# A fused conformer and sparse-attention step on one core: the attention values are turned by VectorE in 32x32 blocks instead of by TensorE

## The chip, the cores and the metric

The kernel runs on 1 core of a Trainium2 chip. The metric is the device time of one execution, in microseconds (us). The kernel before has a median of 2068.45 us over 3 runs (2067.57 to 2069.44).

## The reference, cut to what matters

One layer of a streaming encoder on 256 prompt tokens and 64 sample tokens (T = 320 columns in the kernel), all in float32. One projection of the normalised input gives convolution inputs, queries, keys, values, indexer vectors and gates:

```
h = _rms_norm(x, g_mix)
z = h @ w_in
a, b, q, k, v, qi, ki, wi, ga, gb = jnp.split(z, SPLIT_POINTS, axis=-1)
...
s = jnp.einsum('qhd,qkhd->qhk', q, kg) * (HEAD_DIM ** -0.5)
p = jax.nn.softmax(s, axis=-1)
o = jnp.einsum('qhk,qkhd->qhd', p, vg)
```

There are 16 heads of 128 channels. The values `v` are used twice: they are an output by themselves (`v_p` for the prompt, `v_s` for the sample, token by head by channel), and they are the right factor of the attention product, which wants them with the token on the partition. The projection leaves them the other way round, with the channel on the partition.

## The kernel before

All big products are done as three float32r matmuls each (high times high, high times low, low times high, lines 584 to 586). The work is cut into units. A unit takes 4 weight tiles of 128 rows by 256 columns: SyncE (SP) loads them by one DMA into one of 4 slots of `w_raw` (line 379), ScalarE (ACT) rounds them to `w_hi` (`high_half`, line 950), VectorE (DVE) subtracts to get `w_lo` (`low_half`, line 1308), and TensorE (PE) runs 24 matmuls of 320 columns, 12 for bank 0 and then 12 for bank 1 of a set. At step u, ACT and DVE prepare unit u+2. ACT may overwrite a `w_hi` slot when PE has finished the unit 4 before; SP may refill a `w_raw` slot when DVE has made the `w_lo` of the unit 4 before. Each engine works through its own list in order.

The stage W_HEAD has 8 passes, one for each pair of heads, with 12 units each: 4 for the queries (banks M0 and M1), 4 for the keys (M2, M3), 4 for the values (M0, M1 again). During pass i, the attention of pair i-1 is woven between the units by the list HEAD_STEPS: "scores 0" after unit 1, "scores 1" after unit 2, "values" after unit 3, "probs 0" after unit 5, "out 0" after unit 6, "probs 1" after unit 7, "out 1" after unit 8. The attention of the last pair is woven into the first pass of the next stage, W_MERGE; there "probs 0" and "out 0" come together after unit 5.

DVE also carries the depthwise convolution in this stage: up to three multiply-adds a step (line 1561), at steps 9 and 10 the block transpositions of cached and new keys (lines 1610, 1617), and at step 11 three instructions that store a finished channel group (lines 1565, 1567) and add it to `c_sum` (line 1571).

The keys already go the way of 32x32 blocks: DVE transposes them within 32x32 blocks into `k_blocks`, and SP stores each of the 4 block rows by 4 DMAs in runs of 128 bytes (`store_keys`, lines 413 and 414), one block row behind each of the weight loads 5 to 8. The values go another way: ACT copies M0 and M1 to `vT` (line 1020), which lets PE begin the next pass's queries in these banks; in the step "values" PE transposes `vT` by six 128x128 transpositions (lines 750 and 754), ACT copies the result to `v_tok` (lines 1107 and 1110), and GpSimd (POOL) stores `v_tok` to the outputs (lines 520 and 522). "out 0" and "out 1" multiply by `v_tok` (lines 776, 777, 780).

Of the kernel before, what the change touches and what calls it, by code (L numbers as in the profile page):

```python
# [66 lines left out]
def chunk_causal_conformer_kernel(nc, a, o):  # L67
# [53 lines left out]
    for ph, per_act, per_dve, per_grp in ((W_KI, 3, 0, 1), (W_QI, 2, 0, 1), (W_CONV, 2, 2, 2), (W_HEAD, 6, 0, 3),  # L121
                                          (W_MERGE, 4, 4, 4), (W_OUT, 0, 4, 2), (W_UPA, 0, 4, 2), (W_DNA, 0, 2, 1),
                                          (W_UPB, 0, 4, 2), (W_DNB, 0, 2, 1)):
        ACT_EV[ph], DVE_EV[ph], GROUPS[ph] = (act_n, per_act), (dve_n, per_dve), (grp_n, per_grp)
        act_n += per_act * ph.loops
        dve_n += per_dve * ph.loops
        grp_n += per_grp * ph.loops
# [11 lines left out]
    with ctx:  # L139
# [74 lines left out]
        vT = sb("vT", [P, 2, T])  # L214
# [69 lines left out]
        def sem(name):  # L284
# [24 lines left out]
        ck_full, cv_full, k_out, v_out, v_stored = (  # L309
            sem(n) for n in ("ck_full", "cv_full", "k_out", "v_out", "v_stored"))  # L310
        ck_T_ready, scores_done, v_T_done, k_blocks_ready = (
            sem(n) for n in ("ck_T_ready", "scores_done", "v_T_done", "k_blocks_ready"))
# [31 lines left out]
        HEAD_STEPS = (None, "scores 0", "scores 1", "values", None, "probs 0", "out 0", "probs 1", "out 1")  # L344
        B32 = 32
        N_BLOCK_ROWS = P // B32

        def key_blocks(a, h, c0, c1):

            return k_blocks[a * B32:(a + 1) * B32, h, c0:c1].rearrange("i (b j) -> i b j", j=B32)  # L350
# [12 lines left out]
        EVACS = 5  # L363
        CK_FULL = 2 * N_BLOCK_ROWS * 16
        K_OUT = 4 * N_BLOCK_ROWS * 16
# [3 lines left out]
        def _(sp):  # L369
# [39 lines left out]
            def store_keys(p, a_row):  # L409

                sp.wait_ge(k_blocks_ready, 2 * p + 2)
                for h in range(2):
                    sp.dma_start(blocked(o["k_p"][0, 0], p, a_row, h), key_blocks(a_row, h, 0, TP)).then_inc(k_out, 16)
                    sp.dma_start(blocked(o["k_s"][0, 0], p, a_row, h), key_blocks(a_row, h, TP, T)).then_inc(k_out, 16)
# [15 lines left out]
            with sp.Fori(1, W_HEAD.loops) as i:  # L430
                for u in range(12):
                    load_head(i, u)
                    if u in (3, 4):
                        sp.wait_ge(ck_T_ready, 2 * i)
                        load_cached_keys(sp, i, (2 * u - 6, 2 * u - 5))
                    if 5 <= u < 9:
                        store_keys(i - 1, u - 5)
            for u in range(14):
                load_merge(0, u)
                if 5 <= u < 9:  # L440
                    store_keys(PAIRS - 1, u - 5)
# [29 lines left out]
        def _(pool):  # L471

            pool.sem_inc(v_stored, 1)
# [43 lines left out]
            def store_values(p):  # L517

                pool.wait_ge(t_evac, EVACS * p + 3)
                pool.dma_start(o["v_p"][0, 0].rearrange("(t p) h d -> p t (h d)", p=P)[:, :, ds(p * NU, NU)],  # L520
                               v_tok[:, 0:2, :]).then_inc(v_out, 16)
                pool.dma_start(o["v_s"][0, 0].rearrange("t h d -> t (h d)")[:, ds(p * NU, NU)],
                               v_tok[TS:P, 2, :]).then_inc(v_out, 16)


# [9 lines left out]
            with pool.Fori(0, PAIRS - 1) as p:  # L535
                store_values(p)

                pool.wait_ge(pv_done, 2 * p + 3)
                load_cached_values(p + 1)
                pool.wait_ge(v_out, 32 * p + 32)  # L540
                pool.sem_inc(v_stored, 1)
# [10 lines left out]
            store_values(PAIRS - 1)  # L552
            pool.wait_ge(v_out, 32 * PAIRS)
            pool.wait_ge(k_out, K_OUT * PAIRS)
            pool.sem_inc(v_stored, 1)
# [4 lines left out]
        def _(pe):  # L560
# [165 lines left out]
            def attend(p, step):  # L726
# [3 lines left out]
                if step in ("scores 0", "scores 1"):  # L730
                    h = int(hh)

                    pe.wait_ge(ck_T_ready, 2 * p + 2)
                    pe.wait_ge(scored, 2 * p + h + 1)
                    q = q_prompt[h]
                    if h == 0:

                        for n in range(2):
                            mm(S1[:, 0:PAST], q_sample[n], ck_T[:, n, :], start=n == 0, stop=n == 1)  # L739
                        for n in range(2):  # L740
                            mm(S1[:, PAST:SK], q_sample[n], kT[:, n, TP:T], start=n == 0, stop=n == 1)
                    mm(S0[:, 0:P], q[:, 0:P], kT[:, h, 0:P], start=True, stop=True)
                    mm(S0[:, P:P + TP], q[:, P:TP], kT[:, h, 0:TP], start=True, stop=True).then_inc(scores_done, 1)  # L743
                elif step == "values":

                    pe.wait_ge(t_evac, EVACS * p + 1)
                    pe.wait_ge(o_lo_done, 2 * p + 1)
                    for t in range(2):
                        for h in range(2):
                            done = tr(T1[:, t * NU + h * P:t * NU + (h + 1) * P], vT[:, h, t * P:(t + 1) * P],  # L750
                                      ident[:])
                    done.then_inc(v_T_done, 1)
                    for h in range(2):
                        done = tr(T0[:, h * P:(h + 1) * P], vT[:, h, T - P:T], ident[:])
                    done.then_inc(v_T_done, 1)
                elif step in ("probs 0", "probs 1"):

                    pe.wait_ge(p_ready, 2 * p + hh + 1)
                    pe.wait_ge(t_evac, EVACS * p + (5 if hh else 3))
                    tr(T1[:, 0:P], b[:, 0:P], ident[:])  # L760
                    tr(T1[:, P:2 * P], b[:, P:2 * P], ident[:])
                    tr(T1[:, 2 * P:3 * P], b[:, 2 * P:3 * P], ident[:]).then_inc(pT_done, 1)
                    if not hh:

                        for n, c in enumerate((0, P, SK - P)):
                            done = tr(S1[:, n * P:(n + 1) * P], b[:, PP + c:PP + c + P], ident[:])
                        done.then_inc(pT_done, 1)
                else:
                    h = int(hh)

                    pe.wait_ge(t_evac, EVACS * p + (6 if h else 5))
                    pe.wait_ge(cv_full, 16 * p + 16)
                    pe.wait_ge(o_lo_done, 2 * p + h + 1)
                    hc = slice(h * P, (h + 1) * P)
                    out = T0[:, 3 * TS:3 * TS + T]
                    mm(out[:, 0:TP], v_tok[:, 0, hc], pT[:, 0:TP], start=True, stop=False)  # L776
                    mm(out[:, P:TP], v_tok[:, 1, hc], pT[:, TP:PP], start=False, stop=True)
                    mm(out[:, TP:T], cv_tok[:, 0, hc], pT_past[:, h * TS:(h + 1) * TS], start=True, stop=False)
                    mm(out[:, TP:T], cv_tok[:, 1, hc], pT_past[:, P + h * TS:P + (h + 1) * TS], start=False, stop=False)
                    mm(out[:, TP:T], v_tok[:, 2, hc], pT[:, PP + h * TS:PP + (h + 1) * TS], start=False, stop=True)\  # L780
                        .then_inc(pv_done, 1)
# [3 lines left out]
            def head_units(i, extra):  # L785
                for u in range(12):
                    g = u // 4
                    free = None
                    if g == 0 and not isinstance(i, int):
                        free = (act_evac, lambda b: at(ACT_EV, W_HEAD, i, b - 1))  # L790
# [33 lines left out]
            def merge_units(i, extra=None):  # L824
                for u in range(14):
# [4 lines left out]
                    if g == 0 and isinstance(i, int):  # L830
                        free = (act_evac, lambda b: at(ACT_EV, W_MERGE, 0, b - 1))
# [99 lines left out]
        def _(act):  # L931
# [160 lines left out]
            def attend(p, u):  # L1092
# [10 lines left out]
                if u == 3:  # L1103

                    act.wait_ge(v_stored, p + 1)
                    act.wait_ge(v_T_done, 2 * p + 1)
                    act_fn(v_tok[:, 0:2, :].rearrange("p t c -> p (t c)"), T1[:, 0:2 * NU], ACT.Copy)\
                        .then_inc(t_evac, 1)
                    act.wait_ge(v_T_done, 2 * p + 2)
                    act_fn(v_tok[TS:P, 2, :], T0[TS:P, 0:NU], ACT.Copy).then_inc(t_evac, 1)  # L1110
# [24 lines left out]
            for i0 in (0, 1):  # L1135
# [4 lines left out]
                for u in range(12):  # L1140
# [8 lines left out]
                    if u % 4 == 3:  # L1149
# [3 lines left out]
                        if i0:  # L1153
                            wait = ((scores_done, 2 * i), (k_blocks_ready, 2 * i), (v_T_done, 2 * i))[g]
                        if g == 0:
                            evac_queries(i, u, wait)
                        else:
                            evac(W_HEAD, i, u, g, (None, kT, vT)[g], ACT.Copy, wait)
# [5 lines left out]
            for i0 in (0, 1, 2):  # L1164
                loop = ExitStack()
                i = (0, None, last_merge)[i0] if i0 != 1 else loop.enter_context(act.Fori(1, last_merge))
                for u in range(14):
# [11 lines left out]
                    if i0 == 0 and u in S_HI_AT:  # L1179
# [3 lines left out]
                        act.wait_ge(v_stored, PAIRS + 1)  # L1183
# [112 lines left out]
        def _(dve):  # L1296
# [321 lines left out]

            v.memset(c_sum[:], 0.0).then_inc(conv_summed, 1)

            dve.wait_ge(pads, 1)
            for u in range(12):
                low_half(W_HEAD, 0, u + 2)
                transpose_blocks(0, u)
                convolve(0, u)
            with dve.Fori(1, PAIRS) as i:
                step.enter(i, CONV_STEPS + 7, 1)
                for u in range(12):
# [3 lines left out]
                    convolve(i, u)  # L1632
                step.leave(PAIRS - 1)
# [206 lines left out]
```

## Time and profile before

| | |
|---|---|
| median of 3 runs | 2068.45 us (2067.57 to 2069.44) |
| the profiled execution | 2069.26 us, of which the span of the trace is 2067.7 us |
| busy in the span | PE 2048.3 us, DVE 1111.4 us, ACT 822.6 us, POOL 55.7 us |
| one pass of W_HEAD with attention | some 49.1 us, 8 passes from about 210 to 597 us |
| DMA in a pass | 16 engines busy 0.57 of the time, 152 GB/s |

The span runs from the first to the last instruction. Times of rows are counted from its start. A matmul's duration reaches over into the next ones, since they are pipelined; the distance between two starts is what it costs PE. "Granted clock" 1.00 is the higher of TensorE's two levels (2.4 GHz), 0.50 the lower (1.2 GHz).

### The profile page before, as it was taken

How to read it: one execution, taken by the hardware profiler on the slowest of the kernel's cores; microseconds unless marked ns; L12 is line 12 of the kernel's file. 1: busy time of each engine (PE TensorE's matmuls, PEld its weight loads, DVE VectorE, ACT ScalarE, POOL GpSimd, SP SyncE). 2: the span in 40 equal slices, each digit the busy share in tenths (PEclk: the TensorE clock that was granted, in tenths of full speed). 3: DMA queues.
4: the chain of work that ended last, by engine and by line, in shares of the span. 5: the costliest groups of instructions: out<-in, count | busy, mean ns of one | idle time of the engine just before them, and what ended most of it. 6: DMA issues, size and time to landing. Idle time of an engine off the chain costs nothing.

```text
span 2067.7 us, 37782 instructions
## 1 busy us (share of the span) xinstructions
PE 2048.3 (99%) x13977; PEld 2034.7 (98%) x13977; DVE 1111.4 (54%) x1642; ACT 822.6 (40%) x1149; POOL 55.7 (3%) x71
## 2 busy tenths in 40 slices
PE   9999999999999999999999999999999999999997
PEld 8999999999999999999999999999999999999997
DVE  6865777777776344333556444444444333344454
ACT  5633344444436433333445333333333323233343
POOL 2200000000010000000000000000000000000000
PEclk9999999999999999999999999999999999999998
DMA  7445555555545445544444544554454444444443
GB/s 197 123 143 157 150 157 151 150 145 156 146 137 152 152 142 153 157 147 151 130 146 151 163 152 139 156 153 139 154 153 148 145 153 152 142 153 140 144 134 110
DMA packets 337645, 306.20 MB, mean 148 GB/s; under 512 B 51743, under 2 KB 334455, under 8 KB 337600
## 3 DMA queue, kind: packets, MB, share of 16 engines
q1 hardware_dynamic: 335488, 300.07, 48.6%
q0 software_dynamic: 2080, 5.52, 0.8%
q8 instruction: 28, 0.46, 0.1%
q14 instruction: 17, 0.14, 0.0%
q10 hardware_dynamic: 32, 0.01, 0.0%
HBM read 297.36 MB, written 8.19 MB: 148 GB/s over the span
## 4 chain that ended last, share of the span: by engine, by line
PE 97%; DVE 1%; DMA 1%; issue 0%; ACT 0%; SPq 0%; DVEq 0%; ACTq 0%
PE M L584 26%; PE M L585 26%; PE M L586 26%; PE T L585 5%; PE T L586 5%; PE T L584 5%; DMA x_tok<-in_x_prompt 1%; PE T L776 0%; PE S L743 0%; PE S L907 0%; PE S L739 0%; DVE w_lo L1308 0%; DVE c_all L1654 0%; PE S L652 0%; PE T L780 0%
## 5 line engine op out<-in xcount | busy, mean ns | idle before, releaser
L1308 DVE TENSOR_TENSOR w_lo<-w_raw,w_hi 128x1024 fp32r<-128x1024 f32 (+1 forms) x556 | 670.8, 1221 | 559.9 <-ACT w_hi L950 545.5
L950 ACT ACTIVATE w_hi<-w_raw 128x1024 fp32r<-128x1024 f32 (+1 forms) x556 | 573.6, 1051 | 555.3 <-PE M L586 374.0
L584 PE MATMUL M<-h_hi,w_hi 128*128 128x320 f32 x1792 | 561.3, 313 | 2.6 <-DVE w_lo L1308 2.5
L585 PE MATMUL M<-h_lo,w_hi 128*128 128x320 f32 x1792 | 554.3, 309 | 0.0
L586 PE MATMUL M<-h_hi,w_lo 128*128 128x320 f32 x1792 | 554.3, 309 | 0.0
L584 PE MATMUL M<-o_hi,w_hi 128*128 128x320 f32 x1664 | 513.5, 309 | 0.0
L586 PE MATMUL M<-o_hi,w_lo 128*128 128x320 f32 x1664 | 513.1, 308 | 0.0
L585 PE MATMUL M<-o_lo,w_hi 128*128 128x320 f32 x1664 | 513.1, 308 | 0.0
L584 PEld LDWEIGHTS M<-h_hi,w_hi 128*128 128x128 f32 x1792 | 337.2, 188 | 4.9 <-issue 4.4
L585 PEld LDWEIGHTS M<-h_lo,w_hi 128*128 128x128 f32 x1792 | 337.1, 188 | 0.5
L586 PEld LDWEIGHTS M<-h_hi,w_lo 128*128 128x128 f32 x1792 | 336.9, 188 | 0.0
L585 PEld LDWEIGHTS M<-o_lo,w_hi 128*128 128x128 f32 x1664 | 312.6, 188 | 0.1
L584 PEld LDWEIGHTS M<-o_hi,w_hi 128*128 128x128 f32 x1664 | 312.6, 188 | 0.1
L586 PEld LDWEIGHTS M<-o_hi,w_lo 128*128 128x128 f32 x1664 | 312.6, 188 | 0.0
L585 PE MATMUL T<-act_lo,w_hi 128*128 128x320 f32 x704 | 218.3, 310 | 0.0
L584 PE MATMUL T<-act_hi,w_hi 128*128 128x320 f32 x704 | 218.1, 310 | 0.0
L586 PE MATMUL T<-act_hi,w_lo 128*128 128x320 f32 x704 | 217.6, 309 | 0.0
L1561 DVE SCALAR_TENSOR_TENSOR acc<-u_cur,w_cur,acc 128x350 f32<-128x350 f32 x240 | 138.9, 579 | 5.7
L586 PEld LDWEIGHTS T<-act_hi,w_lo 128*128 128x128 f32 x704 | 132.6, 188 | 0.0
L584 PEld LDWEIGHTS T<-act_hi,w_hi 128*128 128x128 f32 x704 | 132.4, 188 | 0.0
L585 PEld LDWEIGHTS T<-act_lo,w_hi 128*128 128x128 f32 x704 | 132.3, 188 | 0.0
L1246 ACT ACTIVATE act_hi<-act_f 128x320 f32 (+1 forms) x44 | 20.8, 472 | 134.9 <-DVE act_f L1753 134.9
(311 smaller groups left out, 1314.4 us busy)
## 6 DMA issues: line engine op xcount, KB each, us to landing
w_raw<-in_w_in SPq DMA_DIRECT2D x208, 512.0 KB, 3.8
w_raw<-in_w_gate SPq DMA_DIRECT2D x88, 512.0 KB, 4.1
w_raw<-in_w_up SPq DMA_DIRECT2D x88, 512.0 KB, 4.5
w_raw<-in_w_down SPq DMA_DIRECT2D x88, 512.0 KB, 3.4
w_raw<-in_w_attn_out SPq DMA_DIRECT2D x32, 512.0 KB, 4.9
w_raw<-in_w_out SPq DMA_DIRECT2D x32, 512.0 KB, 3.5
w_raw<-in_w_conv_out SPq DMA_DIRECT2D x16, 512.0 KB, 3.8
x_tok<-in_x_prompt SPq DMA_DIRECT2D x4, 512.0 KB, 9.3
```

Source lines behind the costliest of these rows:

```text
L584: mm(out, w_hi[:, s, wc:wc + m], x_hi, start=start, stop=False)
L585: mm(out, w_hi[:, s, wc:wc + m], x_lo, start=False, stop=False)
L586: done = mm(out, w_lo[:, s, wc:wc + m], x_hi, start=False, stop=stop)
L950: act_fn(w_hi[:, s, 0:n], w_raw[:, s, 0:n], ACT.Copy).then_inc(hi_ready, 1)
L1246: act_fn(act_hi[:, ds(i * 2 + b, 1), :], act_f[:, b, :], ACT.Copy)\
L1308: v.tensor_tensor(w_lo[:, s, 0:n], w_raw[:, s, 0:n], w_hi[:, s, 0:n].bitcast(f32), ALU.subtract)\
L1561: v.scalar_tensor_tensor(out=acc[:], in0=u_cur[:, t:t + CW], scalar=w_cur[:, t:t + 1], in1=acc[:], op0=ALU.mult, op1=ALU.add).then_inc(dve ...
```

## The change

The values take the way of the keys, and come back from the result. At the end of a pass DVE transposes the two accumulator banks straight into `v_blocks` in 32x32 blocks (`value_blocks`); the two instructions also replace ACT's copies as what frees M0 and M1 for the next pass. SP stores `v_blocks` by 16 DMAs in runs of 128 bytes (two block rows behind load 7, two behind load 8 of the next pass), waits behind load 10 until these stores have landed, and loads `v_tok` back from `v_p` and `v_s` by two DMAs. The key stores move from behind loads 5, 6, 7, 8 to behind 5, 6, 9, 11. PE's step "values", ACT's copies to `vT` and `v_tok` and POOL's stores are gone. PE waits for the load (`v_full`) before "out". In the merge stage ACT waits for three semaphores in place of one.

```
+        EVACS = 3
+        K_ROW_AT, V_ROWS_AT, V_LOAD_AT = {5: 0, 6: 1, 9: 2, 11: 3}, {7: (0, 1), 8: (2, 3)}, 10
...
+            def load_values(p):
+
+                sp.wait_ge(v_out, V_OUT * p + V_OUT)
+                sp.dma_start(v_tok[:, 0:2, :], values(o["v_p"][0, 0].rearrange("(t p) h d -> p t h d", p=P), p))\
+                    .then_inc(v_full, 16)
+                sp.dma_start(v_tok[TS:P, 2, :], values(o["v_s"][0, 0].rearrange("t (o h) d -> t o h d", o=1), p).rearrange("t o c -> t (o c)"))\
+                    .then_inc(v_full, 16)
+
+            def store_pair(p, u):
+                if u in K_ROW_AT:
+                    sp.wait_ge(k_blocks_ready, 2 * p + 2)
+                    store_blocks(p, K_ROW_AT[u], k_blocks, o["k_p"], o["k_s"], k_out)
+                for a_row in V_ROWS_AT.get(u, ()):
+                    sp.wait_ge(v_blocks_ready, 2 * p + 2)
+                    store_blocks(p, a_row, v_blocks, o["v_p"], o["v_s"], v_out)
+                if u == V_LOAD_AT:
+                    load_values(p)
...
-                elif step == "values":
-
-                    pe.wait_ge(t_evac, EVACS * p + 1)
-                    pe.wait_ge(o_lo_done, 2 * p + 1)
-                    for t in range(2):
-                        for h in range(2):
-                            done = tr(T1[:, t * NU + h * P:t * NU + (h + 1) * P], vT[:, h, t * P:(t + 1) * P],
-                                      ident[:])
-                    done.then_inc(v_T_done, 1)
-                    for h in range(2):
-                        done = tr(T0[:, h * P:(h + 1) * P], vT[:, h, T - P:T], ident[:])
-                    done.then_inc(v_T_done, 1)
...
                     pe.wait_ge(cv_full, 16 * p + 16)
+                    pe.wait_ge(v_full, 32 * p + 32)
...
                     if g == 0 and not isinstance(i, int):
-                        free = (act_evac, lambda b: at(ACT_EV, W_HEAD, i, b - 1))
+                        free = (v_blocks_ready, lambda b: 2 * i + (b - 1))
...
-                if u == 3:
-
-                    act.wait_ge(v_stored, p + 1)
-                    act.wait_ge(v_T_done, 2 * p + 1)
-                    act_fn(v_tok[:, 0:2, :].rearrange("p t c -> p (t c)"), T1[:, 0:2 * NU], ACT.Copy)\
-                        .then_inc(t_evac, 1)
-                    act.wait_ge(v_T_done, 2 * p + 2)
-                    act_fn(v_tok[TS:P, 2, :], T0[TS:P, 0:NU], ACT.Copy).then_inc(t_evac, 1)
...
+            def value_blocks(i):
+
+                if not isinstance(i, int):
+                    dve.wait_ge(v_out, V_OUT * i)
+                for b in range(2):
+                    group_tile(W_HEAD, i, 11, 2, b)
+                    v.transpose(v_blocks[:, b, :], SET[0][b][:, 0:T]).then_inc(v_blocks_ready, 1)
...
             with dve.Fori(1, PAIRS) as i:
                 step.enter(i, CONV_STEPS + 7, 1)
                 for u in range(12):
@@
                     transpose_blocks(i, u)
                     convolve(i, u)
+                value_blocks(i)
                 step.leave(PAIRS - 1)
```

## Rows read from the trace of the kernel before

**Rows 1.** The page: busy time, and the chain that ended last.

```profile
PE 2048.3 (99%) x13977; PEld 2034.7 (98%) x13977; DVE 1111.4 (54%) x1642; ACT 822.6 (40%) x1149; POOL 55.7 (3%) x71
...
PE 97%; DVE 1%; DMA 1%; issue 0%; ACT 0%; SPq 0%; DVEq 0%; ACTq 0%
```

**Rows 2.** Timeline of PE around one "values" step: start us, us, what.

```profile
318.72 0.31 PE L586 MATMUL M<-h_hi,w_lo 128*128 128x320 f32 x1
318.87 0.60 PE L750 MATMUL T<-ident,vT 128*128 128x128 f32 x4
319.31 0.38 PE L754 MATMUL T<-ident,vT 128*128 128x128 f32 x2
...
319.67 0.31 PE L585 MATMUL M<-h_lo,w_hi 128*128 128x320 f32 x1
```

**Rows 3.** Timelines of DVE and PE around the last "values" step, in W_MERGE.

```profile
613.69 1.21 DVE L1308 TENSOR_TENSOR w_lo<-w_raw,w_hi 128x1024 fp32r<-128x1024 f32 x1
...
614.14 0.60 PE L750 MATMUL T<-ident,vT 128*128 128x128 f32 x4
...
615.05 0.39 PE L584 MATMUL M<-h_hi,w_hi 128*128 128x320 f32 x1
```

**Rows 4.** Timeline of PE: the first matmul of the next pass.

```profile
351.32 0.31 PE L584 MATMUL M<-h_hi,w_hi 128*128 128x320 f32 x1
```

**Rows 5.** Timeline of DVE from "out 1" to the end of the same pass.

```profile
341.60 0.49 DVE L1599 TENSOR_TENSOR o_lo<-T,o_hi 128x320 f32 x1 [1.98 <-ACT o_hi L1131]
...
351.88 0.49 DVE L1571 TENSOR_TENSOR c_sum<-c_sum,c_all 128x320 f32<-128x320 f32 x1
```

**Rows 6.** The lines of the tile k_blocks: duration ns min/median/max; landing.

```profile
L1617 DVE STREAM_TRANSPOSE k_blocks<-kT x16: 468/486/506, 247.8 to 594.2; 128x320 f32<-128x320 f32 x16
...
DMA to landing us min/median/max: 2.2/2.8/4.0
```

**Rows 7.** The end of pass 0 and of pass 7 (timelines).

```profile
251.39 0.49 DVE L1571 TENSOR_TENSOR c_sum<-c_sum,c_all 128x320 f32<-128x320 f32 x1
...
253.03 0.31 PE L584 MATMUL M<-h_hi,w_hi 128*128 128x320 f32 x1
...
596.91 0.31 PE L584 MATMUL M<-h_hi,w_hi 128*128 128x320 f32 x1
...
597.49 0.49 DVE L1571 TENSOR_TENSOR c_sum<-c_sum,c_all 128x320 f32<-128x320 f32 x1
```

**Rows 8.** PE's waits and the granted clock (column PEclk) behind them.

```profile
621.32 0.61 PE L584 MATMUL M<-h_hi,w_hi 128*128 128x320 f32 x1 [2.51 <-DVE w_lo L1308]
...
622.30:623.30 1.00, 1.00 (x5) 1.00 (x5) 0.28 (x1) 0.98 (x2) 0.92 (x2) 0.50 1.01 294
...
624.30:625.30 1.00, 1.00 (x8) 1.00 (x7) 0.32 (x1) 0.00 (x0) 0.50 (x1) 0.87 0.54 184
...
16.99 0.66 PE L622 MATMUL S<-ident,x_tok 128*128 128x128 f32 x4 [0.92 <-DMA x_tok<-in_x_prompt]
```

**Rows 9.** Timelines of SP's issues and of PE's "out 0", one pass.

```profile
317.17 0.36 SPq L413 DMA_DIRECT2D out_k_p<-k_blocks  x1
...
318.21 0.32 SPq L413 DMA_DIRECT2D out_k_p<-k_blocks  x1
...
324.36 6.52 SPq L379 DMA_DIRECT2D w_raw<-in_w_in  x3
...
330.75 0.59 PE L776 MATMUL T<-pT,v_tok 128*128 128x256 f32 x2
```

**Rows 10.** The page, DMA issues: KB each, median us to landing.

```profile
w_raw<-in_w_in SPq DMA_DIRECT2D x208, 512.0 KB, 3.8
...
w_raw<-in_w_attn_out SPq DMA_DIRECT2D x32, 512.0 KB, 4.9
```

**Rows 11.** Timelines of SP's issues and of PE's "out 0" in W_MERGE.

```profile
614.93 0.40 SPq L379 DMA_DIRECT2D w_raw<-in_w_in  x1
...
627.89 0.70 PE L776 MATMUL T<-pT,v_tok 128*128 128x256 f32 x2 [0.16 <-ACT pT L1124]
```

More of the change, by code:

```diff
@@ L120, in chunk_causal_conformer_kernel @@
     act_n = dve_n = grp_n = 0
-    for ph, per_act, per_dve, per_grp in ((W_KI, 3, 0, 1), (W_QI, 2, 0, 1), (W_CONV, 2, 2, 2), (W_HEAD, 6, 0, 3),
+    for ph, per_act, per_dve, per_grp in ((W_KI, 3, 0, 1), (W_QI, 2, 0, 1), (W_CONV, 2, 2, 2), (W_HEAD, 4, 0, 3),
                                           (W_MERGE, 4, 4, 4), (W_OUT, 0, 4, 2), (W_UPA, 0, 4, 2), (W_DNA, 0, 2, 1),
@@ L213, in chunk_causal_conformer_kernel @@
         ck_T = sb("ck_T", [P, 2, PAST])
-        vT = sb("vT", [P, 2, T])
+        v_blocks = sb("v_blocks", [P, 2, T])
         SW = P + TP + SK
@@ L308, in chunk_causal_conformer_kernel @@
             sem(n) for n in ("conv_tail_T", "conv_rows_ready", "conv_tail_out"))
[L309 to L312, printed above, removed]
+        ck_full, cv_full, k_out, v_out, v_full = (
+            sem(n) for n in ("ck_full", "cv_full", "k_out", "v_out", "v_full"))
+        ck_T_ready, scores_done, v_blocks_ready, k_blocks_ready = (
+            sem(n) for n in ("ck_T_ready", "scores_done", "v_blocks_ready", "k_blocks_ready"))
         pT_done, pv_done, t_evac = sem("pT_done"), sem("pv_done"), sem("t_evac")
@@ L343, in chunk_causal_conformer_kernel, with block_rows @@
         HALVES = (slice(0, D // 2), slice(D // 2, D))
-        HEAD_STEPS = (None, "scores 0", "scores 1", "values", None, "probs 0", "out 0", "probs 1", "out 1")
+        HEAD_STEPS = (None, "scores 0", "scores 1", None, None, "probs 0", "out 0", "probs 1", "out 1")
         B32 = 32
         N_BLOCK_ROWS = P // B32
-        def key_blocks(a, h, c0, c1):
-            return k_blocks[a * B32:(a + 1) * B32, h, c0:c1].rearrange("i (b j) -> i b j", j=B32)
+        K_OUT_DMAS = 4 * N_BLOCK_ROWS
+        K_ROW_AT, V_ROWS_AT, V_LOAD_AT = {5: 0, 6: 1, 9: 2, 11: 3}, {7: (0, 1), 8: (2, 3)}, 10
+        def block_rows(x, a, h, c0, c1):
+            return x[a * B32:(a + 1) * B32, h, c0:c1].rearrange("i (b j) -> i b j", j=B32)
         def blocked(x, p, a, h):
@@ L361, in load_cached_keys @@
                                     blocked(a["cache_k"][0, 0], p, a_row, h)).then_inc(ck_full, 16)
-        EVACS = 5
+        EVACS = 3
+        V_OUT = K_OUT_DMAS * 16
         CK_FULL = 2 * N_BLOCK_ROWS * 16
-        K_OUT = 4 * N_BLOCK_ROWS * 16
+        K_OUT = K_OUT_DMAS * 16
         @block.sync
@@ L408, in _, with store_blocks, values @@
                     load(W_CONV, i, u, w_in, KU * (u % 4), i * NU + (C_B, C_A)[u // 4], also_next=u == 3, waited=u == 4)
-            def store_keys(p, a_row):
-                sp.wait_ge(k_blocks_ready, 2 * p + 2)
+            def store_blocks(p, a_row, x, prompt, sample, done):
                 for h in range(2):
-                    sp.dma_start(blocked(o["k_p"][0, 0], p, a_row, h), key_blocks(a_row, h, 0, TP)).then_inc(k_out, 16)
-                    sp.dma_start(blocked(o["k_s"][0, 0], p, a_row, h), key_blocks(a_row, h, TP, T)).then_inc(k_out, 16)
+                    sp.dma_start(blocked(prompt[0, 0], p, a_row, h), block_rows(x, a_row, h, 0, TP)).then_inc(done, 16)
+                    sp.dma_start(blocked(sample[0, 0], p, a_row, h), block_rows(x, a_row, h, TP, T)).then_inc(done, 16)
+            def values(x, p):
+                return x[:, :, ds(2 * p, 2)].rearrange("p t h d -> p t (h d)")
+            def load_values(p):
[13 more added lines that the diff above has]
+                    load_values(p)
             def load_head(i, u):
@@ L435, in _ @@
                         load_cached_keys(sp, i, (2 * u - 6, 2 * u - 5))
-                    if 5 <= u < 9:
-                        store_keys(i - 1, u - 5)
+                    store_pair(i - 1, u)
             for u in range(14):
                 load_merge(0, u)
-                if 5 <= u < 9:
-                    store_keys(PAIRS - 1, u - 5)
+                store_pair(PAIRS - 1, u)
             with sp.Fori(2, W_MERGE.loops + 1) as j:
@@ L471, in _ @@
         def _(pool):
-            pool.sem_inc(v_stored, 1)
             nc.gpsimd.memset(ident[:], 0.0).then_inc(consts, 1)
@@ L515, in load_cached_values @@
                 pool.dma_start(cv_tok[:], cv_v[:, :, ds(p * NU, NU)]).then_inc(cv_full, 16)
[L517 to L523, printed above, removed]
             pool.wait_ge(small_out, 32)
@@ L535, in _ @@
             with pool.Fori(0, PAIRS - 1) as p:
-                store_values(p)
                 pool.wait_ge(pv_done, 2 * p + 3)
                 load_cached_values(p + 1)
-                pool.wait_ge(v_out, 32 * p + 32)
-                pool.sem_inc(v_stored, 1)
             for q in range(2):
@@ L551, in _ @@
                     .then_inc(squared, 1)
-            store_values(PAIRS - 1)
-            pool.wait_ge(v_out, 32 * PAIRS)
+            pool.wait_ge(v_out, V_OUT * PAIRS)
             pool.wait_ge(k_out, K_OUT * PAIRS)
-            pool.sem_inc(v_stored, 1)
             pool.wait_ge(conv_tail_out, 32)
@@ L743, in attend @@
                     mm(S0[:, P:P + TP], q[:, P:TP], kT[:, h, 0:TP], start=True, stop=True).then_inc(scores_done, 1)
-                elif step == "values":
-                    pe.wait_ge(t_evac, EVACS * p + 1)
-                    pe.wait_ge(o_lo_done, 2 * p + 1)
-                    for t in range(2):
-                        for h in range(2):
-                            done = tr(T1[:, t * NU + h * P:t * NU + (h + 1) * P], vT[:, h, t * P:(t + 1) * P],
-                                      ident[:])
-                    done.then_inc(v_T_done, 1)
-                    for h in range(2):
-                        done = tr(T0[:, h * P:(h + 1) * P], vT[:, h, T - P:T], ident[:])
-                    done.then_inc(v_T_done, 1)
                 elif step in ("probs 0", "probs 1"):
                     pe.wait_ge(p_ready, 2 * p + hh + 1)
-                    pe.wait_ge(t_evac, EVACS * p + (5 if hh else 3))
+                    pe.wait_ge(t_evac, EVACS * p + (3 if hh else 1))
                     tr(T1[:, 0:P], b[:, 0:P], ident[:])
@@ L769, in attend @@
                     h = int(hh)
-                    pe.wait_ge(t_evac, EVACS * p + (6 if h else 5))
+                    pe.wait_ge(t_evac, EVACS * p + (4 if h else 3))
                     pe.wait_ge(cv_full, 16 * p + 16)
+                    pe.wait_ge(v_full, 32 * p + 32)
                     pe.wait_ge(o_lo_done, 2 * p + h + 1)
@@ L830, in merge_units @@
                     if g == 0 and isinstance(i, int):
-                        free = (act_evac, lambda b: at(ACT_EV, W_MERGE, 0, b - 1))
+                        free = (v_blocks_ready, lambda b: 2 * PAIRS + (b - 1))
                     if g == 1 and isinstance(i, int) and u == 4:
@@ L1148, in _ @@
                                 .then_inc(conv_rows_ready, 1)
-                    if u % 4 == 3:
+                    if u in (3, 7):
                         g = u // 4
@@ L1153, in _ @@
                         if i0:
-                            wait = ((scores_done, 2 * i), (k_blocks_ready, 2 * i), (v_T_done, 2 * i))[g]
+                            wait = ((scores_done, 2 * i), (k_blocks_ready, 2 * i))[g]
                         if g == 0:
@@ L1157, in _ @@
                         else:
-                            evac(W_HEAD, i, u, g, (None, kT, vT)[g], ACT.Copy, wait)
+                            evac(W_HEAD, i, u, g, kT, ACT.Copy, wait)
                 if i0:
@@ L1182, in _ @@
                         act.wait_ge(s_f_ready, c + 4)
-                        act.wait_ge(v_stored, PAIRS + 1)
+                        act.wait_ge(k_out, K_OUT * PAIRS)
+                        act.wait_ge(v_full, 32 * PAIRS)
+                        act.wait_ge(pv_done, H + 1)
                         act_fn(s_hi[:, c:c + 4, :], c_all[:, c:c + 4, :], ACT.Copy).then_inc(s_hi_ready, 1)
@@ L1625, in _ @@
                 convolve(0, u)
+            value_blocks(0)
             with dve.Fori(1, PAIRS) as i:
```

## The prediction

> **What bounds the kernel now.** I read the page first. TensorE (PE) is busy 2048.3 us of the span of 2067.7, and 97% of the chain that ended last is PE's [rows 1]. So a part of the change counts only if it takes work off PE or makes PE wait. What PE waited for comes next: from 205 to 600 us the list of its waits is empty; from 595 to 660 us it holds one of 2.5 us for `w_lo` and one of 0.2 us [rows 8, 11]. The stage that is changed therefore runs at PE's own pace: matmuls of 320 columns start 0.147 us apart (0.15 in [rows 2]), a unit takes 24 of them, 3.52 us. ACT and DVE are mostly idle in the sums, but the sums don't say whether DVE is late at one point. For that I read the timelines at the three places where PE will depend on something new: the end of a pass, "out 0" in a pass, and "out 0" in the merge stage.
>
> **What is removed.** The "values" step costs PE six transpositions a pass. The start of the last matmul before them is 318.72, that of the second after them 319.67 [rows 2]: 0.95 us, against 0.29 for two matmuls without them. So 0.66 us, in each of 8 passes. In the last one the saving is hidden: PE starts unit 4 at 615.05, but the transpositions began at 614.14 and their 0.66 were over at 614.80; PE waited for `w_lo`, which ended at 613.69 + 1.21 = 614.90 [rows 3]. That `w_lo` follows DVE's chain from "scores 0" on, which doesn't contain the transpositions, and its time stays. Gain: 7 x 0.66 = 4.6 us. ACT's copies (two into `vT`, two into `v_tok`) and POOL's two stores go too; I cost them at nothing, since no wait of PE in this stage leads to ACT or POOL.
>
> The Trainium skill, VectorE: DVE Perf Modes, section The three transpose paths, gives 390 ns for a 128x128 transposition on TensorE; by it six would save 2.3 us a pass, 16 us in seven. The rows show starts 0.11 us apart (four in 0.44 us, [rows 2]); that is a latency and not what one costs in a row, and the rows are used.
>
> **What is added: the end of a pass.** In place of ACT, DVE now frees M0 and M1, and PE's first matmul of the next pass waits for the first of DVE's two transpositions. Bank 0 is complete 12 matmuls (1.76 us) before the unit ends, so this would be free if DVE came in time. It doesn't. DVE takes its list in order, and `value_blocks` stands behind step 11. From `o_lo` at 341.60 (released by "out 1") DVE works without a pause worth naming: two or three multiply-adds at each step, three `w_lo`, the block transpositions of keys, `c_sum` last, which starts at 351.88 [rows 5]. PE's next pass begins at 351.32 [rows 4]. All of this chain hangs on PE's "out 1", so it comes back at the same distance in each pass and does not mend itself.
>
> The price: `c_sum` starts 0.56 us after PE wants the bank; it takes 0.49, of which the next instruction overlaps up to 0.08; say 0.45. The transposition of 128x320 out of an accumulator has no row. The nearest is the same from SBUF: 0.486 us (0.468 to 0.506) [rows 6]; I take 0.49. From DVE's end to PE's first matmul 0.15 (614.90 to 615.05, [rows 3]). And the first matmul after a wait costs some 0.08 more than one in the stream (0.23 to the second at 319.67 after the change of work in [rows 2]; about the same after a wait). Sum: 0.56 + 0.45 + 0.49 + 0.15 + 0.08 = 1.73; I take 1.7, bounds 1.5 and 1.9. Bank 1 is transposed 0.45 later and is wanted 1.76 later: free.
>
> How often: pass 7 ends the same way, `c_sum` at 597.49 and PE at 596.91, 0.58 apart. Pass 0, which has no attention in it, has `c_sum` at 251.39 and PE at 253.03: DVE is 1.6 us early there, and pays nothing [rows 7]. So seven times: 7 x 1.7 = +11.9 us (10.5 to 13.3). Behind the waiting transposition on DVE stands the next `w_lo`, which PE needs two units later; nobody waits for that.
>
> **What is added: "out 0" in a pass.** SP issues four DMAs of a block row in some 2.08 us (two start 1.04 apart, [rows 9]). Eight behind load 7 end before load 8 is due at 316.57. Eight behind load 8 run from 317.2 to 321.3, load 9 slips by 0.3, its four key stores end at 324.2, and load 10 goes out as before at 324.36 [rows 9]. The last value store, issued at 320.9, lands 2.8 later at 323.7 (4.0 at the longest, [rows 6]), so the wait at 325.0 is met. The load of `v_tok`, 320 KB, comes behind load 10's 512 KB, which lands 3.8 after issue at 328.2 [rows 10]; at the rate of the engines 1 us more: 329.2. PE wants it at 330.75 less the 0.66 removed, 330.1. It is in time by 0.9 us: no cost. The stall at the start of the pass moves PE and this chain together. What is queued behind SP's wait is load 11, which ACT needs only after unit 7: hidden by about 5 us.
>
> **What is added: "out 0" in the merge stage.** Here it comes one unit earlier, and SP is later. Load 7 goes out at 614.93 [rows 11]. Then 8 stores to 619.4, load 8 and 8 stores to 623.9, load 9 and 4 stores to 626.3, load 10, the wait, the load of `v_tok` at about 627. Load 10 lands 3.8 to 4.9 after issue [rows 10], at 630.1 to 631.2, `v_tok` 1 us later: 631.1 to 632.2. PE is ready at 627.9 less 0.16 for its present wait [rows 11]. So PE waits some 3.4 us, once; bounds 2.5 and 5. A wait of 2.51 us in this trace was followed by the lower clock level: 0.50 in the row, 0.87 in the slice from 624.3, so about 3.1 us at half the pace [rows 8], during which 12 matmuls were done and not 21: 1.4 us. A longer wait should bring the same. Together +4.8 us (2.5 to 6.5).
>
> **The sum.** -4.6 + 11.9 + 4.8 = +12.1 us. The profiled execution took 2069.26 us (span 2067.7 and 1.56 around it); it would take 2081.4. The median of the runs is 0.8 lower: 2068.45 + 12.1 = 2080.6. I forecast **2080.6 us**, slower by 0.6%. A measurement of this kernel tells about 0.2% (4.1 us) from no change.
>
> **The rivals.**
> A, the forecast, 0.57: 2080.6; its own range 2076 to 2085.
> B, the clock falls after each of the seven waits too: 1.7 us lies between the 0.92 us wait at 16.99, after which matmuls kept their pace, and the 2.51 us one, after which they didn't [rows 8]. It is nearer to the first, but not by much. Price 7 x 1.4 = 9.8: 2090.4. Chance 0.17.
> C, `v_tok` comes late in the passes as well: 16 more stores of small packets a pass. If they land 1.5 us later than the key stores do, the wait of SP shifts the load past the margin of 0.9, and PE waits some 0.6 to 1 us in 7 passes: +4 to 7, 2086. Against it, a store of the same shape lands in 2.8 us in the same traffic. The Trainium skill, DMA: Bandwidth & Descriptors, section Specifications, speaks for it: transfers under 512 bytes are read, modified and written. The k stores have such runs and show no more than 4.0 us [rows 6]; how 16 in a row do, no row here shows. Chance 0.12.
> D, the load in the merge stage is hidden after all (weights land early): -4.6 + 11.9 = +7.3, 2075.8. Chance 0.06.
> E, the other side: DVE is not late at the end of the pass. It decides from the point where DVE's chain between "out 1" and `c_sum` is shorter by 1.7 us, for instance because ACT, free of its copies, releases it earlier. Then only -4.6 + 4.8 is left, or -4.6 if D holds too: 2068.7 or 2063.9. Against it: the chain is full of DVE's own work, and its start hangs on PE and not on ACT's copies. Chance 0.08: half within 0.2%, half faster.
>
> **How the numbers follow.** A, B, C and D are slower: 0.92. E splits into 0.04 same and 0.04 faster. For 8 in 10 the range holds A and D with the low end of the stall (-4.6 + 10.5 + 0 = +5.9, 2074.4), C, and most of B: 2074 to 2091.
>
> **What would show it.** After the change: PE's list of waits with DVE's transposition of `v_blocks`, 7 times, 1.5 to 1.9 us each, at the first matmul of a pass, none after pass 0; one wait of 2.5 to 5 us at line 776's product in the merge stage for a DMA of `v_tok`; DVE's transposition near 0.49 us; PE's instructions fewer by 48; granted clock 1.00 in the passes. I am wrong if the waits at the start of a pass are missing (E), if the clock in them falls (B), or if "out 0" waits in every pass (C).

## The result and the profile after

| | before | after |
|---|---|---|
| median, same chip | 2068.01 us (2067.11 to 2069.44, 4 runs) | 2081.86 us (2081.27 to 2083.30, 4 runs) |
| the profiled execution | 2069.26 us, span 2067.7 | 2081.27 us, span 2079.5 |
| PE busy, matmul instructions | 2048.3 us, 13977 | 2046.8 us, 13929 |
| DVE, ACT, POOL busy | 1111.4, 822.6, 55.7 us | 1116.9, 808.6, 46.4 us |

The change makes the kernel slower by 0.66%: the ratio is 1.0066, interval 1.0054 to 1.0078. Between the two profiled executions it is 12.0 us, between the medians 13.9.

The page after, as in [rows 1]: PE has 48 instructions fewer and less busy time, and its share of the chain that ended last falls from 97% to 92%. DVE's rises from 1% to 3%, and `v_blocks` is named as what ended 9.8 us of PE's idle time. The fourth line is of part 5: line, engine, operation, count, busy us, mean ns, then idle before it.

```profile
PE 2046.8 (98%) x13929; PEld 2030.9 (98%) x13929; DVE 1116.9 (54%) x1658; ACT 808.6 (39%) x1117; POOL 46.4 (2%) x55
...
PE 92%; DVE 3%; issue 2%; DMA 1%; SPq 1%; ACT 1%; DVEq 0%; ACTq 0%
...
L590 PE MATMUL M<-h_hi,w_hi 128*128 128x320 f32 x1792 | 561.8, 313 | 13.1 <-DVE v_blocks L1614 9.8
```

The list of PE's waits from 200 to 700 us (us in all, times, the longest), the stage that is changed and the first pass of the merge stage. Before, it held one wait of 2.5 us and one of 0.2 us.

```profile
PE M L590 <- DVE v_blocks L1614: 9.8, 7, 1.6
PE T L771 <- DMA v_tok<-out_v_s: 4.2, 2, 3.5
PE M L590 <- DVE w_lo L1297: 3.3, 2, 2.5
```

All of the loss is in the first two rows and in what follows them. The first row, at the start of a pass: the timeline of DVE, with its end of a pass (compare [rows 5]), and that of PE at the end of another pass (compare [rows 4, 7]).

```profile
342.24 0.49 DVE L1588 TENSOR_TENSOR o_lo<-T,o_hi 128x320 f32 x1 [1.97 <-ACT o_hi L1118]
...
352.52 0.49 DVE L1560 TENSOR_TENSOR c_sum<-c_sum,c_all 128x320 f32<-128x320 f32 x1
352.93 0.91 DVE L1614 STREAM_TRANSPOSE v_blocks<-M 128x320 f32<-128x320 f32 x2
353.76 1.18 DVE L1297 TENSOR_TENSOR w_lo<-w_raw,w_hi 128x1024 fp32r<-128x1024 f32 x1
```

```profile
301.47 0.31 PE L592 MATMUL M<-h_hi,w_lo 128*128 128x320 f32 x1
303.16 0.41 PE L590 MATMUL M<-h_hi,w_hi 128*128 128x320 f32 x1 [1.38 <-DVE v_blocks L1614]
303.41 0.30 PE L591 MATMUL M<-h_lo,w_hi 128*128 128x320 f32 x1
```

From 301.47 to 303.16 are 1.69 us, where two starts in the stream are 0.147 apart: 1.54 us lost. The first matmul behind the wait takes 0.25 to the next start, another 0.10. So 1.64 us for each pass start. The bracket shows 1.38, because it counts from the end of the last matmul. The gap stands before passes 2 to 7 (1.69) and before the merge stage (1.87), and not after pass 0, which has no attention in it.

The second row is the load of `v_tok` in the merge stage: SP's issues and PE's "out 0" (compare [rows 11]).

```profile
622.49 0.40 SPq L382 DMA_DIRECT2D w_raw<-in_w_in  x1
622.93 0.50 SPq L415 DMA_DIRECT2D out_v_p<-v_blocks  x1
...
630.78 0.45 SPq L416 DMA_DIRECT2D out_v_s<-v_blocks  x1
631.27 0.44 SPq L382 DMA_DIRECT2D w_raw<-in_w_attn_out  x1
...
633.76 0.43 SPq L382 DMA_DIRECT2D w_raw<-in_w_attn_out  x1
634.23 0.52 SPq L424 DMA_DIRECT2D v_tok<-out_v_p  x1
634.79 0.50 SPq L426 DMA_DIRECT2D v_tok<-out_v_s  x1
```

```profile
634.62 0.70 PE L852 MATMUL S<-c_sq,ones 128*128 128x320 f32 x2
638.84 1.04 PE L771 MATMUL T<-pT,v_tok 128*128 128x256 f32 x2 [3.51 <-DMA v_tok<-out_v_s]
```

From load 7 to the load of `v_tok` SP spends 11.7 us, on sixteen value stores, loads 8 to 10 and four key stores. From the start of the two matmuls ahead of it to "out 0" are 4.22 us; that distance was 0.86 in the kernel before, so 3.36 us are lost:

```profile
627.03 0.70 PE L857 MATMUL S<-c_sq,ones 128*128 128x320 f32 x2
```

Behind this wait the granted clock (the column after PE's busy time) falls to its lower level, as it does behind the `w_lo` wait that is there in both kernels:

```profile
629.00:630.00 1.00, 1.00 (x4) 0.50 1.04 300
...
639.00:640.00 1.00, 1.00 (x4) 0.50 0.85 267
...
642.00:643.00 1.00, 1.00 (x7) 0.79 0.02 1
```

The second fall costs 1.58 us: "out 0" comes 10.95 us later than before (638.84 against 627.89), and "out 1" 12.53 later (649.21 against 636.68). The budget of the two profiled executions up to there:

| term | us | from |
|---|---|---|
| start-up, most of it a shorter wait for `x_tok` (0.19 for 0.92); nothing that was changed | -0.9 | pass 1 begins 0.89 us earlier than before |
| six transpositions, in 7 passes | -4.6 | 7 x 0.66 |
| waits at the start of a pass | +11.6 | 6 x 1.64 + 1.72 |
| `v_tok` late in passes 1 and 2 | +1.2 | gaps 1.04 and 0.27 for 0.15, and 0.10 behind each |
| `v_tok` in the merge stage | +3.4 | 3.36 and the 0.08 behind the last pass start |
| clock behind it | +1.6 | above |
| sum; measured 12.5 | +12.3 | |

### The profile page after: what moved, and what is told of

Same layout as the page of the kernel before. It is cut to its first block, busy times and chain, and to the rows that moved or that the text cites. A ratio compares the mean times of both kernels' runs of the same rounds, so it can differ in the third digit from the quotient of the medians.

```text
span 2079.5 us, 37874 instructions
## 1 busy us (share of the span) xinstructions
PE 2046.8 (98%) x13929; PEld 2030.9 (98%) x13929; DVE 1116.9 (54%) x1658; ACT 808.6 (39%) x1117; POOL 46.4 (2%) x55
## 4 chain that ended last, share of the span: by engine, by line
PE 92%; DVE 3%; issue 2%; DMA 1%; SPq 1%; ACT 1%; DVEq 0%; ACTq 0%
PE M L590 25%; PE M L591 24%; PE M L592 24%; PE T L591 5%; PE T L592 5%; PE T L590 5%; DVE acc L1550 1%; DMA x_tok<-in_x_prompt 1%; DVE w_lo L1297 0%; DMA v_tok<-out_v_s 0%; PE T L771 0%; DVE c_all L1653 0%; DVE k_blocks L1606 0%; PE S L749 0%; PE S L745 0%
## 5 line engine op out<-in xcount | busy, mean ns | idle before, releaser
L590 PEld LDWEIGHTS M<-h_hi,w_hi 128*128 128x128 f32 x1792 | 337.4, 188 | 17.3 <-DVE v_blocks L1614 9.9
```

The lines of the kernel that those rows point to most:

```text
L590: mm(out, w_hi[:, s, wc:wc + m], x_hi, start=start, stop=False)
```

## The experiments

The first four kernels ran on one chip beside the kernel before (2067.89 us there, 27 runs), the last four on another (2068.18 us, 14 runs). Ratios are against the kernel before of the same chip.

### The transpositions ahead of the end-of-pass work of DVE

```
 for u in range(12):
...
+    if u == 11: value_block(i, 0)
     low_half(...)
+    if u == 11: value_block(i, 1)
     transpose_blocks(i, u)
     convolve(i, u)
-value_blocks(i)
```

> The changed kernel, with one thing moved: VectorE turns bank 0 of the values before the last w_lo of a pass and bank 1 right behind it, ahead of the copies to c_all and the addition to c_sum. Nothing is left out. My theory: the seven waits of PE at the start of a pass (gap of 1.69 us between two matmuls where 0.15 is normal) come only from where VectorE has the transposition in its list, so they go: 7 x 1.6 = 11 us less, 2070.7 us, and the waits for v_tok stay (0.7 us in the first pass, 3.5 us in the merge stage). Rival: VectorE as such has no room at the end of a pass, whatever the order; then w_lo or the next pass's first products come late instead and the time stays within 3 us of 2081.9.

Measured: 2071.05 us (2069.48 to 2072.14, 10 runs), ratio 1.0016 (1.0007 to 1.0025). That is 10.8 us less than the change, for the same work in another order. DVE now has the first transposition behind it while PE is still on the last unit of the pass, and all seven waits are gone from the list:

```profile
299.97 0.52 DVE L1613 STREAM_TRANSPOSE v_blocks<-M 128x320 f32<-128x320 f32 x1
300.41 1.18 DVE L1297 TENSOR_TENSOR w_lo<-w_raw,w_hi 128x1024 fp32r<-128x1024 f32 x1
301.51 0.50 DVE L1613 STREAM_TRANSPOSE v_blocks<-M 128x320 f32<-128x320 f32 x1
...
302.33 0.49 DVE L1560 TENSOR_TENSOR c_sum<-c_sum,c_all 128x320 f32<-128x320 f32 x1
```

```profile
PE T L771 <- DMA v_tok<-out_v_s: 5.1, 1, 5.1
```

So the price of the pass starts is one of order, not of the transpositions. What is left over is the wait for `v_tok` in the merge stage (and 0.3 us in pass 1, too short for the list, where I had expected 0.7). In this execution the clock did not fall behind the `w_lo` wait; PE came to "out 0" that much earlier and waited longer. The lower clock then lasted longer too, from 625.1 to 632.0 us, and from "out 0" to "out 1" are 11.38 us, against 10.37 in the profile of the change and 8.79 in that of the kernel before.

### The stores and the load earlier on SP

```
-K_ROW_AT, V_ROWS_AT, V_LOAD_AT = {5: 0, 6: 1, 9: 2, 11: 3}, {7: (0, 1), 8: (2, 3)}, 10
+K_ROW_AT, V_ROWS_AT, V_LOAD_AT = {8: 0, 9: 1, 10: 2, 11: 3}, {5: (0, 1), 6: (2, 3)}, 7
```

> The changed kernel, with only SP's order changed: value stores behind loads 5 and 6, the load of v_tok behind load 7, key stores behind 8, 9, 10, 11. Nothing is left out. My theory: the wait for v_tok in the merge stage (gap of 4.22 us) and the lower clock behind it, and the small waits in the passes, come only from how late SP issues the load; they go, 3.4 + 1.4 + some 1.5 us, to 2075.5 us, while the seven waits for v_blocks stay at 1.4 us each. Rival: the stores in 128-byte runs are slow to land wherever they stand; then SP's wait moves forward with them, weight loads come late and PE waits for w_lo.

Measured: 2076.11 us (2075.45 to 2076.21, 4 runs), ratio 1.0039 (1.0024 to 1.0054), 5.75 us less than the change. PE's list keeps the seven waits for `v_blocks` and has lost both for `v_tok`; in the merge stage the load goes out at 621.94, and "out 0" has only the 0.16 us for ACT that it had before:

```profile
PE M L590 <- DVE v_blocks L1614: 9.7, 7, 1.5
PE M L590 <- DVE w_lo L1297: 3.3, 2, 2.5
PE T L771 <- ACT pT L1111: 0.2, 1, 0.2
```

Of the 5.75, the merge stage holds 3.36 + 1.58 = 4.9 by the budget above; the rest goes with the late loads of passes 1 and 2.

### Both

> Both of the edits of the two runs before this one. My theory: the two costs are independent, so the sum holds: only the gain of the removed transpositions is left, 7 x 0.66 = 4.6 us under the kernel before, 2063.4 us, a ratio of 0.9978. Rival: the readback, or VectorE's added work, costs something by itself that neither of the two waits showed; then it is 2066 us or more.

The edits of the two kernels above together. Measured: 2064.54 us (2062.29 to 2064.88, 11 runs), ratio 0.9979 (0.9970 to 0.9988): 3.4 us faster than the kernel before and 17.3 faster than the change. The list of PE's waits holds no row for values or `v_tok`:

```profile
PE M L590 <- DVE w_lo L1297: 3.3, 2, 2.5
PE T L771 <- ACT pT L1111: 0.2, 1, 0.2
```

The interval, 2.5 to 6.2 us faster, holds the 4.6 of the removed transpositions, so the 1.2 us between 3.4 and 4.6 are not shown to be missing. The profile confirms the 4.6 in their place: from the first matmul of pass 1 to the first of the merge stage are 339.35 us (251.73 to 591.08), against 343.88 in the kernel before (253.03 to 596.91), 4.53 less. The profiled execution was faster than the median by 2.2 us (2062.33): it had a start-up 1.3 us shorter than the profile of before, and no fall of the clock in the merge stage. The `w_lo` row has two waits where the kernel before has one: the 0.66 us saved in the merge stage turn into a wait of 0.74.

### The removed transpositions, doubled in the kernel before

```
+for n in range(2):
     for t in range(2):
         for h in range(2):
             done = tr(T1[...], vT[:, h, t * P:(t + 1) * P], ident[:])
...
     for h in range(2):
         done = tr(T0[...], vT[:, h, T - P:T], ident[:])
```

> The kernel before, with PE's six transpositions of the values done twice in each pass. Nothing is left out. My theory: six cost 0.66 us by their starts, in seven passes; in the eighth PE waits for w_lo right behind them or two units later, so it is hidden: +4.6 us, 2072.6 us. Rival: one costs its whole latency of 0.27 us in the row or more, 6 x 0.27 x 8 = 13 us, 2081 us; or the eighth counts too, +5.3 us.

Measured: 2072.49 us (2071.20 to 2073.63, 11 runs), ratio 1.0021 (1.0012 to 1.0030): 4.6 us more. Six transpositions cost 0.66 us, seven times. The interval, 2.5 to 6.2 us, can't tell seven from eight, but the profile can: the merge stage begins at 601.64, and between the starts of pass 1 and of the merge stage lie 4.47 us more than before; behind the `w_lo` wait, which is 2.19 for 2.51, nothing of the eighth is left. In the timeline the first six start at 319.75 and the second six at 320.40:

```profile
319.75 0.60 PE L751 MATMUL T<-ident,vT 128*128 128x128 f32 x4
320.18 0.38 PE L756 MATMUL T<-ident,vT 128*128 128x128 f32 x2
320.40 0.60 PE L751 MATMUL T<-ident,vT 128*128 128x128 f32 x4
```

### The change, with `v_tok` from another source

```
-sp.wait_ge(v_out, V_OUT * p + V_OUT)
-sp.dma_start(v_tok[:, 0:2, :], values(o["v_p"]...))
+sp.dma_start(v_tok[:, 0:2, :], values(a["cache_v"]...))
...
```

> The changed kernel, with the load of v_tok taken from the cached values, an input, and without SP's wait for the stores (the attention is computed with other values; the same bytes move, the stores are still made). My theory: SP's wait for the stores is met when it comes, and what makes v_tok late in the merge stage is how late SP gets to the load; so the load goes out at the same time, PE's gap there stays near 4.2 us and the time near 2081.9 us. Rival: the stores in 128-byte runs, or reading what was just written, make it late; then the gap shrinks by 1 us or more and the time falls to 2080 us or less.

Measured: 2083.66 us (2081.67 to 2084.52, 4 runs), ratio 1.0067 (1.0050 to 1.0084), the change's own ratio. Without any wait for the stores the load still goes out at 635.10, since SP's issues stand before it, lands in much the same time, and PE waits:

```profile
L425 SPq DMA_DIRECT2D v_tok<-in_cache_v x8: 497/518/549, 276.6 to 635.6; - x8
DMA to landing us min/median/max: 3.9/4.2/5.1
```

```profile
639.92 1.19 PE L770 MATMUL T<-pT,v_tok 128*128 128x256 f32 x2 [5.25 <-DMA v_tok<-in_cache_v]
```

The wait of 5.25 us is longer than the 3.51 of the change, where I had expected the same: here the clock did not fall behind the `w_lo` wait, so PE came earlier, while the load went out as late as before. In all its list names three waits for `v_tok`, 6.5 us, where that of the change names two, 4.2 us; it has not become earlier in the passes either. Neither the stores' landing nor reading back what was just written is what makes `v_tok` late.

### The change, with three large value stores in place of sixteen small ones

```
-for a_row in V_ROWS_AT.get(u, ()):
+if u == 7:
     sp.wait_ge(v_blocks_ready, 2 * p + 2)
-    store_blocks(p, a_row, v_blocks, o["v_p"], o["v_s"], v_out)
+    for t in range(2):
+        sp.dma_start(o["v_p"]...[t], v_blocks[:, :, t * P:(t + 1) * P])
+    sp.dma_start(o["v_s"]..., v_blocks[0:TS, :, 0:P])
```

> The changed kernel, with the 16 value stores of a pass replaced by 3 larger ones in runs of 512 bytes behind load 7 (the same buffer and the same bytes, but written in another order, so the values in the result and in the attention are permuted). My theory: the merge stage's wait is SP's issue time, some 0.5 us for each of 13 stores, 6.5 us; without it the load of v_tok goes out 4 us or more earlier there and the wait goes, as in the run with the stores moved ahead: 2076 us, with the seven waits for v_blocks left. Rival: the load's own landing time decides; then the gap stays at 3 us or more.

Measured: 2076.67 us (2075.89 to 2077.72, 5 runs), ratio 1.0039 (1.0024 to 1.0053). The late loads of the passes are gone, the seven waits at the pass starts are unchanged (9.9 us in all), and in the merge stage a wait of 2.41 is left, where I had expected none. SP's timeline shows why: thirteen stores fewer free the queue, but load 9 must wait for a slot of `w_raw` (it is the second of the group of two issues that ends at 627.92); four key stores and load 10 still come before `v_tok`.

```profile
623.49 4.43 SPq L382 DMA_DIRECT2D w_raw<-in_w_attn_out  x2
627.97 0.50 SPq L415 DMA_DIRECT2D out_k_p<-k_blocks  x1
...
630.05 0.40 SPq L382 DMA_DIRECT2D w_raw<-in_w_attn_out  x1
630.50 0.51 SPq L424 DMA_DIRECT2D v_tok<-out_v_p  x1
```

So the place behind load 10 costs here too, and not only the issue time of the stores. The larger stores land later than the small ones, 3.6 us against 2.1 after issue, which nobody waits for.

### The change, with 0.4 us more on DVE at the end of a pass

```
 def value_blocks(i):
+    v.max(top8[:, 0, :], acc[:, 0:T])
```

> The changed kernel, with one instruction more on VectorE between c_sum and the two transpositions (a maximum over 320 columns of acc, some 0.49 us, of which 0.41 count; nobody reads it). Nothing is left out. My theory: VectorE's list between out 1 and the transposition is what PE waits for, to the last instruction; so each of the seven gaps grows from 1.69 to 2.1 us, +2.9 us, 2084.8 us. Rival: the transposition is released by something else (the last matmul of the unit, a DMA), and the gaps stay at 1.7 us; or the longer waits bring the lower clock, then another 1.4 us for each, up to 2094 us.

Measured: 2089.62 us (2088.40 to 2090.65, 4 runs), ratio 1.0098 (1.0082 to 1.0115). Six of the gaps grew from 1.69 to 2.08, the last to 2.17 (it is 1.77 to 1.92 in the other kernels with these waits), by what the instruction takes from one start to the next (355.07 to 355.48), so DVE's chain passes on to PE one for one:

```profile
354.66 0.49 DVE L1560 TENSOR_TENSOR c_sum<-c_sum,c_all 128x320 f32<-128x320 f32 x1
355.07 0.48 DVE L1610 MAX8 top<-acc 128x8 f32<-128x320 f32 x1
355.48 0.89 DVE L1615 STREAM_TRANSPOSE v_blocks<-M 128x320 f32<-128x320 f32 x2
```

But seven times 0.40 are 2.8 us, and the median is 7.8 above that of the change. In the profile the rest is largely the clock: behind two of the seven waits, one of 1.77 us and the last, of 1.86, it fell to the lower level, and once more in the start-up (16.8 to 20.2 us).

```profile
508.50:509.50 1.00, 1.00 (x5) 0.50 1.12 310
...
611.00:612.00 1.00, 1.00 (x6) 0.50 1.13 302
```

### The key stores alone at their new places

```
-if 5 <= u < 9:
-    store_keys(i - 1, u - 5)
+if u in (5, 6, 9, 11):
+    store_keys(i - 1, (5, 6, 9, 11).index(u))
```

> The kernel before, with only the key stores moved from behind loads 5, 6, 7, 8 to behind 5, 6, 9, 11. Nothing is left out. My theory: PE waits for nothing in this stage and SP has room of several us, so nothing changes: 2067.9 us within 1 us. Rival: the later key stores hold back the loads behind them and PE waits for w_lo; 2070 us or more.

This is the kernel before with that one move. Measured: 2068.06 us (2066.14 to 2069.60, 10 runs), ratio 0.9997 (0.9987 to 1.0006). The move costs nothing that these runs can tell, by itself.

## Why the prediction was right, step by step

It gave 2080.6 us in a range of 2074 to 2091; the kernel took 2081.86. Its sum of +12.1 us compares with 12.0 between the profiled executions and 13.9 between the medians. That the first two agree so closely is in part luck: the 1.2 us of the passes, which the sum had at nothing, are offset by a start-up that was 0.9 us shorter.

**The removed work.** Predicted 4.6 us, with the eighth step hidden. Measured +4.6 when doubled, and the saving in the merge stage appears as a wait of 0.75 us for `w_lo`. Right, in size and in place. ACT's copies and POOL's stores appear in no list of PE's waits in this stage.

**The end of a pass.** Predicted 1.7 us, seven times, none after pass 0; measured 1.64, seven times, none after pass 0. Of the terms, `c_sum` starts 0.56 us after PE would have wanted the bank (352.52 against 351.96, one step behind 351.81), then 0.41 to the next start (0.45 predicted), the transposition 0.51 (0.49 from [rows 6]), 0.06 to PE (0.15 predicted, from [rows 3]) and 0.10 on the first matmul (0.08). The 0.51 is the median of the rows of the tile, the duration that the trace of before did not have:

```profile
L1614 DVE STREAM_TRANSPOSE v_blocks<-M x16: 473/508/518, 250.9 to 604.2; 128x320 f32<-128x320 f32 x16
...
DMA to landing us min/median/max: 1.4/2.1/3.4
```

Two experiments show that DVE's order is the cause: moving the transpositions ahead took all seven waits away, and 0.41 us more before them added 0.39 to six and about as much to the seventh.

**"out 0" in a pass.** Predicted free, with 0.9 us in hand. Here a term was mis-sized. I placed the load at 325.0 and its landing 4.2 us later, counted from the first of its two DMAs, and for that one it held: in pass 2 of after, which PE begins 0.99 us later than before, it is issued at 326.01 and lands 4.2 us later. But PE waits for the second DMA, which goes out 0.5 us behind the first and takes 4.7. Together that is 1.0 us more than the sum had, and it had 0.9 in hand. Below are the two issues, each with its own landing:

```profile
326.01 0.41 SPq L424 DMA_DIRECT2D v_tok<-out_v_p  x1
DMA to landing us min/median/max: 4.2/4.2/4.2
...
326.51 0.52 SPq L426 DMA_DIRECT2D v_tok<-out_v_s  x1
DMA to landing us min/median/max: 4.7/4.7/4.7
```

PE would want `v_tok` at 331.17, 4.66 us behind the second issue, and starts at 331.29. In pass 1, which no wait at its start pushes back, it wants it 3.68 us behind the second issue and loses 0.89. In pass 3 it lands just as PE wants it; in passes 4 to 7, where the second DMA takes 4.0 to 4.2 us, it is in time by 0.4 to 0.6 us. The cost is 1.2 us once, not in every pass: rival C, which gave 4 to 7, had too much, and its reason was wrong too. The Trainium skill, DMA: Bandwidth & Descriptors, section Specifications, sets 512 bytes as the least transfer for line rate; under that it has a read, modify and write. The stores with 128-byte runs land in 2.1 us here and the three larger ones in 3.6; they differ in size as well as in run length, so no run here tests what the page says of the rate. What the runs show is that without any wait for the stores `v_tok` came no earlier. What the small stores cost is SP's time to issue them: 0.96 us for two in the merge stage.

**"out 0" in the merge stage.** Predicted a wait of 3.4 us and 1.4 for the clock; measured 3.36 and 1.58. Right by each step: load at about 627 (627.3 for the second DMA, less the 7.49 us by which the merge stage starts later), `v_tok` landed at the start of the range 631.1 to 632.2. The earlier place took the wait away. The split between the two terms held because the clock fell behind the `w_lo` wait in the profile of after, as in the trace that the forecast was read from. In three profiles of other kernels where it did not (DVE's order, other source, longer DVE chain) the wait for `v_tok` is 5.1 to 5.4 us, and "out 0" to "out 1" takes 11.1 to 11.5 us where 8.79 is the time at full clock.

**The clock in the passes.** Rival B had 0.17, and the trace of after shows full clock there:

```profile
303.10:353.50 50.40, 48.97 (x334) 48.15 (x334) 38.20 (x74) 21.23 (x39) 0.75 (x1) 1.00 0.60 155
```

It was a near thing: with waits of 1.77 to 1.86 us it set in at two of seven.

**Still open.** Why the clock falls behind the `w_lo` wait in some executions and not in others, and in which of those without a profile it did. The 12.3 us of the budget and the 12.5 measured differ by 0.2 us that are not assigned.

## What to carry to other kernels

When an instruction takes over the freeing of an accumulator, look at its place in its engine's list before its length: the same two transpositions cost 11 us at the end of the list of a pass, and nothing that the list of waits shows around its last `w_lo`. A round trip over the result is as late as the queue that issues it: count every issue before it (here about 0.5 us each), the last of its own DMAs and not the first, and look at the place where the consumer comes soonest, such as the first pass of the next stage. A wait that looks like noise beside a 2,000 us kernel can also take the clock with it.

## What the runs showed of the hardware that was not expected

The granted clock after a wait of PE is not a fixed function of the wait. In four kernels (after, stores earlier, other source, three stores) 28 waits at pass starts with brackets of 1.37 to 1.61 us left it at 1.00. In the kernel with the longer DVE chain, five waits of 1.77 or 1.78 us left it at 1.00, and two, of 1.77 and 1.86, were followed by 0.50. The same wait for `w_lo` in the merge stage (2.19 to 2.53 us in the bracket) was followed by 0.50 in the profiles of four kernels (before, after, stores earlier, doubled transpositions) and by 1.00 in those of six, of which this is one, with both edits:

```profile
615.51 0.39 PE L590 MATMUL M<-h_hi,w_hi 128*128 128x320 f32 x1 [2.52 <-DVE w_lo L1297]
```

```profile
615.50:616.50 1.00, 0.99 (x7) 1.00 0.06 10
```

A fall lasted about 3.4 us (508.3 to 511.7, 610.7 to 614.1) and cost some 1.4 to 1.6 us. Behind the three waits for `v_tok` of 5.1 to 5.4 us it lasted 6.8 us, the first 1.1 to 1.8 of them still in the wait, and cost 2.3 to 2.7; behind that of 3.51 us it lasted 3.4, and behind that of 2.41 (three stores) there was none. This alone moves single executions by a us or two. Where PE meets a late DMA soon afterwards, a fall that stays away gains nothing: its time comes back as a longer wait, with a longer fall behind it.
